# The second modulation computed chunk by chunk inside the expert layers, and the selection cut into steps between the dots

## The diff under test

The first ten chunks of the second modulation are computed in the first expert layer, one after each up block from block 4 on, the last two in the second layer; the chunks pass through the two ring slots that aren't lent, and results leave through PSUM banks 4 to 7. The pool weight and the first query weight of the second layer follow through the same slots. The selection of a pair is cut into 15 steps, one behind each dot but every fourth, beginning with the first dot of the even block. The order of the gathers is the same.

```diff
...
+SHADOW = 4
+STEPS = 15
+HIDDEN = [range(10), range(10, 12)]
+def hidden(l, g):
+    c = HIDDEN[l].start + g - SHADOW
+    return [c] if c in HIDDEN[l] else []
...
-            lent[l] = [len(loads) % RING, (len(loads) + 1) % RING]
-            loads.extend([None, None])
-            freed.extend([("up_used", BLOCKS * GSLOTS * (l + 1))] * 2)
+            lent[l] = turn[0:2]
+            for _ in range(2):
+                enter(None, ("up_used", BLOCKS * GSLOTS * (l + 1)))
+            for k in lent[l]:
+                turn.remove(k)
+        def regain(l, at):
+            turn[at:at] = lent[l]
...
-        stream("mod1", [kn(a["mod_w"][1], 512 * c, 512) for c in range(12)], lambda c: ("modp", mod_part(1, c, 0) + 1))
+        stream("mod1", [kn(a["mod_w"][1], 512 * c, 512) for c in range(10)], lambda c: ("modp", mod_part(1, c, 0) + 1))
+        regain(0, 2)
         stream("pool", [a["pool_w"].rearrange("g (k p) e -> p (g k) e", p=P)], lambda c: ("py_pool", 4))
         stream("wq1", [kn(a["peer_w_q"][1], 512 * c, 512) for c in range(4)], lambda c: ("pq", 8 + 2 * c + 2))
         lend(1)
+        stream("mod1_rest", [kn(a["mod_w"][1], 512 * c, 512) for c in range(10, 12)],
+               lambda c: ("modp", mod_part(1, 10 + c, 0) + 1))
         ZC = [(512 * c, min(512, Z_W - 512 * c)) for c in range(10)]
-        stream("in2", [kn(a["w_in_2"], c0, n) for c0, n in ZC], lambda c: ("pin2", 2 * c + 2))
+        stream("in2", [kn(a["w_in_2"], c0, n) for c0, n in ZC[0:2]], lambda c: ("pin2", 2 * c + 2))
+        regain(1, 0)
+        stream("in2_rest", [kn(a["w_in_2"], c0, n) for c0, n in ZC[2:]], lambda c: ("pin2", 2 * c + 6))
...
-            load_weights("mod1", 2)
+            sp.wait_ge(S["pq"], 8)
+            load_mod1_bias(0)
+            load_weights("mod1", 6)
+            sp.wait_ge(S["mod"], mod_part(1, 4, 0))
+            load_mod1_bias(1)
+            for c in range(6, 10):
+                load_weight(mod_load(1, c))
             sp.wait_ge(S["idx_ready"], 8)
             load_gain(2)
-            sp.wait_ge(S["x_peer"], NT)
-            load_mod_bias(1)
-            for i in range(wat["mod1"] + 2, wat["mod1"] + 12):
-                load_weight(i)
             load_gain(3)
+            sp.wait_ge(S["mod"], mod_part(1, 8, 0))
+            load_mod1_bias(2)
             load_weights("pool", 1)
+            load_weight(wat["wq1"])
             load_gain(4)
-            load_weights("wq1", 4)
+            for c in range(1, 4):
+                load_weight(wat["wq1"] + c)
+            sp.wait_ge(S["pq"], 16)
+            load_mod1_bias(2)
+            load_weights("mod1_rest", 2)
...
                         diagonals(g - 1)
+                    for c in hidden(l, g - 1):
+                        mod_part_out(1, c, 0)
+                    for c in hidden(l, g - 2):
+                        mod_total_out(1, c, 0)
...
-                def top_k(m):
+                def top_k(m, step):
                     t, c = m // 4, m % 4
-                    v.wait_ge(S["ps_ev"], 8 * l + 2 * c + t + 1)
-                    top16(lambda r: v16[:, r // 2, r % 2], lambda r: i16[:, r], lambda r: s16[t][:, 4 * c + r], 4)
-                    for hh in range(2):
-                        ins = v.tensor_tensor(cand[:, hh].rearrange("p (a b) -> p a b", a=16),
-                                              bc(v16[:, hh, 0], 2, 16), bc(v16[:, hh, 1], 1, 16), ALU.add)
-                    link(ins)
-                    top16(lambda r: bv[:, r], lambda r: bp[:, r], lambda r: cand[:, r], 2)
-                    v.tensor_tensor(gate[:, t, 32 * c:32 * c + 32].rearrange("p (g k) -> p g k", g=2), bv, bc(bv[:, :, 0], 2, 16),
-                                    ALU.subtract).then_inc(S["gate_in"], 1)
-                    v.tensor_single_scalar(ab[:, 0], flat(bp), 4, ALU.logical_shift_right)
-                    link(v.tensor_single_scalar(ab[:, 1], flat(bp), 15, ALU.bitwise_and))
-                    v.tensor_copy(abf, ab)
-                    link(v.tensor_copy(i16f.rearrange("p a b c -> p (a b c)"), flat(i16)))
-                    for s in range(2):
+                    if step == 0:
+                        v.wait_ge(S["ps_ev"], 8 * l + 2 * c + t + 1)
+                    if step < 5:
+                        top16(step, lambda r: v16[:, r // 2, r % 2], lambda r: i16[:, r], lambda r: s16[t][:, 4 * c + r], 4)
+                    elif step == 5:
+                        for hh in range(2):
+                            ins = v.tensor_tensor(cand[:, hh].rearrange("p (a b) -> p a b", a=16),
+                                                  bc(v16[:, hh, 0], 2, 16), bc(v16[:, hh, 1], 1, 16), ALU.add)
+                        link(ins)
...
+                    elif step < 11:
+                        top16(step - 6, lambda r: bv[:, r], lambda r: bp[:, r], lambda r: cand[:, r], 2)
...
                         v.scalar_tensor_tensor(out=row, in0=row, scalar=1.0, in1=h[:, t], op0=ALU.mult,
                                                op1=ALU.mult, accum_out=act[:, t, 16 * hh + k:16 * hh + k + 1]).then_inc(
                             S["down_used"], 1)
+                        n = GSLOTS * (g % 2) + k
+                        if g < BLOCKS - 2 and n % 4 < 3 and n - n // 4 < STEPS:
+                            top_k(g // 2 + 1, n - n // 4)
...
                     down(g)
                     if g % 2 == 0:
                         gates(g // 2)
                     weight(g)
-                    if g % 2 == 0 and g // 2 < 7:
-                        top_k(g // 2 + 1)
+                    if g == SHADOW - 1:
+                        v.wait_ge(S["pq"], 8 * (l + 1))
+                        v.tensor_copy(cB, bc(cols[:, 0:8], 2, 32)).then_inc(S["cB"], 1)
                     if g == 9:
                         add_experts(0)
+                    if l == 0 and g == 14:
+                        v.wait_ge(S["mod_ev"], mod_part(1, 6, 0))
+                        gain_into(mod[:, 1], "norm1_1").then_inc(S["gain_used"], 1)
+                        pool_scale = wait_gain(v, "pool")
+                        v.tensor_tensor(mod[:, 2], mod[:, 2], pool_scale, ALU.mult).then_inc(S["gain_used"], 1)
+                if l == 0:
+                    v.wait_ge(S["mod_ev"], mod_part(1, 10, 0))
+                    gain_into(mod[:, 4], "norm2_1").then_inc(S["gain_used"], 1)
+                    v.wait_ge(S["gain_used"], 5)
+                else:
+                    v.wait_ge(S["mod_ev"], mod_part(1, 12, 0))
                 v.wait_ge(S["x_peer"], NT * l + 1)
                 add_experts(1)
                 v.wait_ge(S["x_peer"], NT * (l + 1))
             peer(0)
-            v.tensor_copy(cB, bc(cols[:, 0:8], 2, 32)).then_inc(S["cB"], 1)
...
+                    if g == SHADOW:
+                        pe.wait_ge(S["cB"], 4 + l)
+                        pe.wait_ge(S["pq_ev"], 8 * (l + 1))
+                        pe.wait_ge(S["ps_ev"], 8 * (l + 1))
+                    for c in hidden(l, g):
+                        mod_parts(1, c, 0)
+                    for c in hidden(l, g - 1):
+                        pe.wait_ge(S["in_modb"], 64 * (2 + c // 4 + l))
+                        mod_total(1, c, 0)
             peer(0)
-            pe.wait_ge(S["cB"], 4)
-            pe.wait_ge(S["in_modb"], 128)
-            pe.wait_ge(S["x_peer"], NT)
-            modulation(1, MOD_PARTS[1])
-            pe.wait_ge(S["mod_ev"], mod_part(1, 12, 0))
+            pe.wait_ge(S["mod_ev"], mod_part(1, 10, 0))
             for k in range(8):
                 pe.wait_ge(S["normed"], normed("n1_1", NT))
...
```

More of the change, by code:

```diff
@@ L261, in program @@
         modb = arena[:, ARENA - 1536:ARENA].rearrange("p (g n) -> p g n", g=3)
+        modb1 = hflat[:, 1536:2048]
         assert m1.at <= ARENA - 1536
@@ L302, in kn, with enter @@
             return w.rearrange("(k p) n -> p k n", p=P)[:, :, c0:c0 + n]
-        loads, freed, wat = [], [], {}
+        loads, slots, freed, wat = [], [], [], {}
+        turn = list(range(RING))
+        def enter(load, used):
+            turn.append(turn.pop(0))
+            slots.append(turn[-1])
+            loads.append(load)
+            freed.append(used)
         def stream(tag, aps, used):
             wat[tag] = len(loads)
-            loads.extend(aps)
-            freed.extend(used(c) for c in range(len(aps)))
+            for c, ap in enumerate(aps):
+                enter(ap, used(c))
         lent = {}
         def lend(l):
-            lent[l] = [len(loads) % RING, (len(loads) + 1) % RING]
-            loads.extend([None, None])
-            freed.extend([("up_used", BLOCKS * GSLOTS * (l + 1))] * 2)
+            lent[l] = turn[0:2]
[5 more added lines that the diff above has]
+            turn[at:at] = lent[l]
         stream("mod0", [kn(a["mod_w"][0], 512 * c, 512) for c in range(4)], lambda c: ("modp", mod_part(0, c, 1) + 1))
@@ L340, in mod_load @@
         def mod_load(l, c):
```

(108 more changed lines are left out.)

## What the kernel has to compute

```python
m = jax.nn.silu(c) @ mod_w[l] + mod_b[l]          # 1024 -> 6 x 1024
sh1, sc1, g1, sh2, sc2, g2 = jnp.split(m[:, None, :], 6, axis=-1)
h = rms_norm(x, norm1_g[l]) * (1.0 + sc1) + sh1
y = attn_gmlp_mixer(h, ...) if l == 0 else multiscale_pool(h, pool_w, pool_scale)
x = x + g1 * y
h2 = rms_norm(x, norm2_g[l]) * (1.0 + sc2) + sh2
x = x + g2 * peer_ffn(h2, ...)

def peer_ffn(...):                                 # 8 heads, 128 + 128 sub-keys, 16 experts each
    s = jnp.einsum('thpk,pnk->thpn', q, sub_keys)
    s_top, i_top = lax.top_k(s, 16)
    cand_s = s_top[:, :, 0, :, None] + s_top[:, :, 1, None, :]
    cand_i = i_top[:, :, 0, :, None] * 128 + i_top[:, :, 1, None, :]
    best_s, best_pos = lax.top_k(cand_s.reshape(n, 8, -1), 16)
    idx = jnp.take_along_axis(cand_i.reshape(n, 8, -1), best_pos, axis=-1)
    u = jnp.take(down, idx, axis=0)                # 1024 floats for each token, head and pick
    act = jax.nn.gelu(jnp.einsum('thkd,td->thk', u, xb))
    v = jnp.take(up, idx, axis=0)
    return jnp.einsum('thk,thkd->td', gate * act, v)
```

## The kernel as it stood

| | |
|---|---|
| time, median of 3 | 2854.26 us (2850.88 to 2862.17) |
| the profiled execution | 2849.31 us, span 2847.4 us |
| busy: PE, DVE, ACT, POOL | 2225.7, 1173.8, 500.6, 1024.5 us |
| moved by DMA | 864.07 MB, mean 303 GB/s |
| of it gathers (software queue) | 536.94 MB |

### Profiler output for the unedited kernel

The page is one execution under the profiler, slowest core; times in us unless marked ns, Lnnn a source line. Parts: engine busy times, 40 slices in busy tenths (PEclk is TensorE's granted clock), DMA queues, the critical chain, the costliest instruction groups (busy, mean ns, idle before and its releaser), DMA issues.

```text
span 2847.4 us, 21674 instructions
## 1 busy us (share of the span) xinstructions
PE 2225.7 (78%) x7751; PEld 1110.1 (39%) x7751; DVE 1173.8 (41%) x2823; ACT 500.6 (18%) x1080; POOL 1024.5 (36%) x1028
## 2 busy tenths in 40 slices
PE   6998947678667786947668767779876889999997
PEld 2463913233223333913223323334455444344333
DVE  1241566776666302575776665310253330011001
ACT  2131111112111112111111211120133010000011
POOL 0000457777777700457777777700000000000000
PEclk8967978888889898968889888889966889999999
DMA  8424589999999967689999999934400069999996
GB/s 324 167 79 168 198 311 408 406 409 408 408 407 409 402 237 282 225 311 399 409 409 405 409 408 408 406 135 152 161 32 0 0 248 393 395 394 393 393 394 238
DMA packets 292267, 864.07 MB, mean 303 GB/s; under 512 B 19368, under 2 KB 26664, under 8 KB 291904
## 3 DMA queue, kind: packets, MB, share of 16 engines
q0 software_dynamic: 147456, 536.94, 47.9%
q1 hardware_dynamic: 144704, 325.73, 30.8%
HBM read 861.54 MB, written 1.05 MB: 303 GB/s over the span
## 4 chain that ended last, share of the span: by engine, by line
PE 60%; DMA 20%; DVE 8%; POOL 4%; ACT 4%; issue 2%; SPq 2%; DVEq 0%; ACTq 0%
PE bank L1705 30%; PE bank L1505 17%; DMA arena<-in_w_up 11%; DMA ring<-in_down,arena 7%; PE bank L1951 5%; POOL ring L564 3%; DMA ring<-in_mod_w 2%; DVE ring L1075 2%; SPq L537 2%; PE bank L1559 1%; POOL arena L564 1%; PE bank L1544 1%; PE bank L1545 1%; DVE arena L1075 1%; PE bank L1610 1%
## 5 line engine op out<-in xcount | busy, mean ns | idle before, releaser
L1705 PE MATMUL bank<-arena 128*128 128x512 f32 x1024 | 516.8, 669 | 395.0 <-ACT arena L711 395.0
L1705 PEld LDWEIGHTS bank<-arena 128*128 128x128 f32 x1024 | 218.8, 217 | 691.4 <-issue 351.8
L1075 DVE SCALAR_TENSOR_TENSOR arena<-arena,h 128x1024 f32<-128x1024 f32 x256 | 312.5, 1225 | 398.5 <-DMA arena<-in_down,arena 389.8
L564 POOL DMA_INDIRECT arena<-in_down,arena x256 | 261.2, 1020 | 553.1 <-DVE arena L1059 475.6
L1705 PE MATMUL bank<-ring,arena 128*128 128x512 f32 x1024 | 444.7, 592 | 0.0
L1075 DVE SCALAR_TENSOR_TENSOR ring<-ring,h 128x1024 f32<-128x1024 f32 x256 | 312.6, 1225 | 12.1 <-DMA ring<-in_down,arena 1.6
L564 POOL DMA_INDIRECT arena<-in_up,arena x256 | 263.2, 1028 | 119.0 <-issue 76.5
L711 ACT ACTIVATE arena<-const,arena 128x128 f32<-128x128 f32 x512 | 195.3, 398 | 583.8 <-PE bank L1705 583.8
L1705 PEld LDWEIGHTS bank<-ring,arena 128*128 128x128 f32 x1024 | 194.6, 190 | 244.8 <-issue 244.8
L564 POOL DMA_INDIRECT ring<-in_down,arena x256 | 256.2, 1001 | 80.6 <-issue 62.8
L564 POOL DMA_INDIRECT ring<-in_up,arena x256 | 243.6, 952 | 79.7 <-issue 76.0
(11 more groups left out here) (380 smaller groups left out, 1946.3 us busy)
## 6 DMA issues: line engine op xcount, KB each, us to landing
ring<-in_w_gate SPq DMA_DIRECT2D x32, 2048.0 KB, 18.0
ring<-in_mod_w SPq DMA_DIRECT2D x24, 2048.0 KB, 16.1
ring<-in_w_up SPq DMA_DIRECT2D x16, 2048.0 KB, 19.2
arena<-in_w_up SPq DMA_DIRECT2D x16, 2048.0 KB, 20.0
ring<-in_w_down SPq DMA_DIRECT2D x16, 2048.0 KB, 14.2
arena<-in_w_down SPq DMA_DIRECT2D x16, 2048.0 KB, 19.0
ring<-in_w_in SPq DMA_DIRECT2D x9, 2048.0 KB, 7.8
ring<-in_peer_w_q SPq DMA_DIRECT2D x8, 2048.0 KB, 8.2
```

The lines of the kernel that those rows point to most:

```text
L564: pool.indirect_dma_start(out=gslot(l, k), out_offset=None, in_=table, in_offset=bass.IndirectOffsetOnAxis(ap=idx_all[:, t, 16 * hh + k:16 ...
L1075: v.scalar_tensor_tensor(out=row, in0=row, scalar=1.0, in1=h[:, t], op0=ALU.mult, op1=ALU.mult, accum_out=act[:, t, 16 * hh + k:16 * hh + ...
L1705: ins = pe.matmul(bank[2 * t + c][:, :], diag[:, k % 4], row[:, 512 * c:512 * c + 512], start=hh == 0 and k == 0, stop=hh == 7 and k == GS ...
```

## A guess before measuring

It took transfers to bound the kernel inside the two expert layers (queues' share 1.02 at 408 GB/s). Terms: -69 + 51 + 10 - 26 + 20 = -14 us, so likeliest 2838 us, range 2800 to 2878.

## Timing with the edit

New time over old: 1.0219, so slower.

The changed kernel takes 2916.96 us (median of 8 runs, 2910.14 to 2920.64) against 2854.18 us before (8 runs, 2849.1 to 2862.17): a ratio of 1.0219, 95% interval 1.0206 to 1.0233. It is slower by about 63 us.

A forecast was written before the change was run, and what follows sets the result against it.

The forecast's parts named there:

- The modulation between the layers goes: Between the first expert layer's end (1032.63) and the next norm (1101.70): only the second modulation stands there; its removal saves 69 us.
- Its weights cost 51 us in the first layer and 10 in the second: In the saturated expert loops: about 20 MB more costs 49 to 53 us in the first, two input weights 10 in the second.
- The second pair's selection fills a wait: Before the second down block: twelve of fifteen steps fill VectorE's 14.82 us wait for ScalarE; 13 us gained a layer, 26 in all.
- The steps between the dots cost 2 us a pair: Later selections: twelve steps (11 us) stretch one down block in two; queued gathers hide most, leaving 2 us a pair, 20 in all.
- The prediction's way to a slower kernel: Stretched down block delays TensorE's up block, freeing slots late: 5 us or more a pair, about 2880 us; chance of slower 0.26.

## Looking back

### Why the prediction was wrong

The prediction was 2838 us, from a sum of five terms; measured were 2917. Three terms held (the modulation gone from between the layers, its weights inside the first layer and inside the second), the gain of an earlier start held only where it begins, and the cost of the steps was too small by far, with its mechanism missed.

- **The modulation between the layers goes, -69 us.** Right: from the end of the first layer to the query products of the second it took 68 us less.
- **Its weights cost 51 us in the first layer and 10 in the second, because the gathers saturate the queues.** Right, to within 6 us: with the modulation moved and the selection left whole the layers grew by 57 and 8 us, and the kernel took 2848.05 us, 0.9987 of before (0.9966 to 1.0007). What the move takes away between the layers it gives back inside them, as the bytes are the same and the queues were full there.
- **The second pair's selection fills a wait, so 13 us are gained in each layer, 26 in all.** Right for the first up block alone: in both layers it starts 84.3 us after the query products began instead of 95.5 (in the first 310.60 to 394.86, before 300.19 to 395.68). By the second up block 2.5 us of these 11 were left in the first layer and 1.7 in the second, so most of the 26 us was not a lasting gain; why it goes so soon no run separates.
- **The steps between the dots cost 2 us a pair, 20 in all, as queued gathers hide the rest.** This is the step that failed. A pair of blocks (an even and an odd one) takes 95.2 us instead of 83.3, 12 us more and not 2, and the selection cut into steps, its earlier start included, costs 69 us in the changed kernel and 118 us (2970.29) when it is put alone into the kernel before.

The main cause of the slower kernel is that the dots, run with the steps between them and without a pause, hold up GpSimd's issue of the gathers. An issue took 0.94 us undisturbed, up to 1.99 us beside dots that follow one another, and 1.16 us in the mean of the changed kernel instead of 1.00. GpSimd had next to nothing to spare: with its 0.30 us between two gathers, 65 gathers filled 83 us of 83 before, and 96 of 96 after. The prediction took the full queues (share 1.02, 408 GB/s) for the only bound, and counted on the queue to absorb a delay; but GpSimd was a second bound at nearly the same rate (0.94 and 0.30 us a gather, against 1.28 us of the queues for its 512 KB), so whatever slows its issue by more than these 0.04 us lengthens the pair. Two facts of the trace before could have told it. Inside a layer GpSimd paused for almost nothing but those 0.30 us (440 to 1000 us: us in total, times, longest), and near the start of each layer, where 16 dots found their rows landed, its issues took 1.99 us:

```profile
POOL ring L564 <- issue: 61.3, 201, 0.3
POOL arena L564 <- issue: 58.2, 191, 0.3
POOL arena L564 <- PE bank L1705: 7.6, 25, 0.3
POOL ring L564 <- PE bank L1705: 6.3, 19, 0.8
...
382.36 1.99 POOL L564 DMA_INDIRECT arena<-in_up,arena  x1 [0.30 <-issue]
384.65 1.99 POOL L564 DMA_INDIRECT arena<-in_up,arena  x1 [0.30 <-issue]
```

What in the dots does it was settled by moving one input, in the kernel before with the steps put in. With the token read from PSUM, the memory that TensorE sums into, so that only the gathered row comes from SBUF, that kernel took 74 us less (2896.37 instead of 2970.29) at the same dot length of 1.22 us, and nearly every issue was back at 0.94 us (966 of 1024 took at most 1.0 us, instead of 693); the same edit without the steps left the time within 0.3% (2847.94). So a dot with both inputs in SBUF holds the issue until the dot ends. The steps differ in the same way: in the changed kernel all 42 issues that began during a step's addition, comparison or product of two SBUF inputs took over 1.0 us, but none of the 45 that began during a search for maxima, which has one input, and with the token in PSUM none of the 39 that began during the finding of indices.

The Trainium skill, "SBUF — State Buffer", section "Who interferes with whom", says that a VectorE instruction with two SBUF inputs contends with a GpSimd instruction that reads SBUF. This gather reads its indices there, and the trace agrees: an issue that began within a dot ended 0.88 us after the dot. That it is the reading of the indices that waits, no run separates.

The prediction's way to a slower kernel, that the stretched down block delays TensorE's up block by some 5 us a pair, wasn't what slowed it. When ScalarE made the diagonals ahead of the GELU, so that this delay fell away, the time stayed (2920.92 us) and TensorE waited for gathered rows instead. But the trace points at it as second in line: with the issue freed by the token in PSUM (in the kernel before with the steps) the pair still took 89.0 us against 83.1 without steps, GpSimd now waiting for slots, and 48 us of the steps' cost stayed. That these 48 us are this delay isn't shown; both edits together weren't tried.

### What to carry to other kernels

Before work is moved into the gaps of an engine, look at what else uses those gaps: here between two dots, which before were paced by the arriving rows, GpSimd got its gathers issued. An engine with a low busy share can still be a bound: add its fixed pause per instruction (0.30 us to 0.94 us here) and see whether the sum fills the stretch. Moving transfers into a stretch whose queues are full returns about what it takes.

### What the runs showed of the hardware

- The length of a held issue depends on the beat of the dots. An issue that waited for a dot ends 0.88 us after it, and the next begins 0.30 us later, 1.18 us in all. At one dot in 1.15 us that just misses the end of the next dot, so there is one gather in two dots, 2.29 us; with a wait behind each dot, at one dot in 1.27 us, it comes in time for every one, and an issue takes 0.96 us.
- A dot of 128 x 1024 floats took the same 1.22 us with one input in PSUM as with both in SBUF.
